# A two-model transformer forward pass on one core: what each stage's first turn asks for, and when

**Profile.** The page is one execution under the profiler, slowest core; times in us unless marked ns, Lnnn a source line. Parts: engine busy times, 40 slices in busy tenths (PEclk is TensorE's granted clock), DMA queues, the critical chain, the costliest instruction groups (busy, mean ns, idle before and its releaser), DMA issues. The chain is left out here.

```text
span 3875.3 us, 49918 instructions
## 1 busy us (share of the span) xinstructions
PE 3779.1 (98%) x19292; PEld 3109.7 (80%) x19292; DVE 2499.8 (65%) x3320; ACT 1510.2 (39%) x2113; POOL 335.9 (9%) x211
## 2 busy tenths in 40 slices
PE   9999999999999999999999999999999999999998
PEld 7988864988988898786498898875887887887886
DVE  7764766657674776575765776576767763467753
ACT  4342431443342433242244334257244542344541
POOL 2410000001320241000000141020000000000000
PEclk9999999999999999999999999999999999999999
DMA  3222220002223222321001222311232222222222
GB/s 132 92 93 98 97 87 1 1 23 109 97 92 104 98 97 91 108 91 65 1 1 49 105 96 86 105 61 28 108 109 87 97 85 91 108 98 88 97 92 81
DMA packets 52734, 314.81 MB, mean 81 GB/s; under 512 B 6638, under 2 KB 7472, under 8 KB 24436
## 3 DMA queue, kind: packets, MB, share of 16 engines
q1 hardware_dynamic: 52596, 312.94, 23.0%
HBM read 308.65 MB, written 2.10 MB: 80 GB/s over the span
## 5 line engine op out<-in xcount | busy, mean ns | idle before, releaser
L145 PE MATMUL bank<-hidden_hi,w_hi 128*128 128x512 f32 (+1 forms) x2400 | 911.9, 380 | 16.9 <-DVEq L374 6.6
L147 PE MATMUL bank<-hidden_hi,w_lo 128*128 128x512 f32 (+1 forms) x2400 | 907.6, 378 | 0.0
L146 PE MATMUL bank<-hidden_lo,w_hi 128*128 128x512 f32 (+1 forms) x2400 | 907.5, 378 | 0.0
L285 DVE TENSOR_TENSOR w_lo<-w_raw,w_hi 128x2048 fp32r<-128x2048 f32 (+1 forms) x238 | 481.1, 2021 | 360.5 <-ACT w_hi L280 360.0
L280 ACT ACTIVATE w_hi<-w_raw 128x2048 fp32r<-128x2048 f32 (+1 forms) x238 | 403.2, 1694 | 556.0 <-PE bank L147 518.9
L145 PEld LDWEIGHTS bank<-hidden_hi,w_hi 128*128 128x128 f32 x2400 | 454.5, 189 | 115.8 <-DVEq L272 16.0
L147 PEld LDWEIGHTS bank<-hidden_hi,w_lo 128*128 128x128 f32 x2400 | 454.1, 189 | 84.1
L146 PEld LDWEIGHTS bank<-hidden_lo,w_hi 128*128 128x128 f32 x2400 | 454.6, 189 | 82.8 <-issue 0.2
L145 PE MATMUL bank<-ffn_act_hi,w_hi 128*128 128x512 f32 x704 | 273.9, 389 | 0.0
L146 PE MATMUL bank<-ffn_act_lo,w_hi 128*128 128x512 f32 x704 | 273.9, 389 | 0.0
L147 PE MATMUL bank<-ffn_act_hi,w_lo 128*128 128x512 f32 x704 | 273.9, 389 | 0.0
(11 more groups left out here) (518 smaller groups left out, 7238.5 us busy)
## 6 DMA issues: line engine op xcount, KB each, us to landing
w_raw<-in_w_gu SPq DMA_DIRECT2D x131, 1024.0 KB, 4.7
w_raw<-in_w_down SPq DMA_DIRECT2D x96, 704.0 KB, 4.0
w_raw<-in_w_in SPq DMA_DIRECT2D x28, 1024.0 KB, 4.7
w_raw<-in_w_xattn SPq DMA_DIRECT2D x24, 1024.0 KB, 4.7
w_raw<-in_w_out SPq DMA_DIRECT2D x8, 1024.0 KB, 5.8
w_raw<-in_w_xattn_o SPq DMA_DIRECT2D x8, 1024.0 KB, 4.7
hyena_dft<-in_c_dft SPq DMA_DIRECT2D x6, 1024.0 KB, 7.5
w_raw<-in_w_qkv SPq DMA_DIRECT2D x6, 1024.0 KB, 4.7
```

The source lines that it names most:

```text
L145: nc.tensor.matmul(out, w_hi, x_hi, start=start, stop=False)
L146: nc.tensor.matmul(out, w_hi, x_lo, start=False, stop=False)
L147: return nc.tensor.matmul(out, w_lo, x_hi, start=False, stop=stop)
L285: nc.vector.tensor_tensor(self.lo[:, slot, 0:width], self.raw[:, slot, 0:width], self.hi[:, slot, 0:width].bitcast(F32), ALU.subtract)\
```

**Starting point.**

| what | value |
|---|---|
| median of three runs | 3866.99 us |
| the profiled execution's own time | 3878.09 us |
| span of its profile | 3875.3 us |
| PE (TensorE matmul) busy | 3779.1 us, 98% |
| DVE (VectorE) busy | 2499.8 us, 65% |
| ACT (ScalarE) busy | 1510.2 us, 39% |
| POOL (GpSimd) busy | 335.9 us, 9% |
| mean granted TensorE clock | 0.986 |
| block ends (line 87) | 23 |

**Task.**

```python
def first_block(x, ...):
    for i in range(DEPTH):                                   # DEPTH = 2, D_MODEL = 1024, D_FF = 2816, SEQ = 512
        x = x + 0.5 * _swiglu(_rmsnorm(x, ffn1_norm[i]), ffn1_w_gate[i], ffn1_w_up[i], ffn1_w_down[i])
        proj = _rmsnorm(x, mix_norm[i]) @ w_in[i]
        ...                                                  # gated delta rule on half the width: o_dn; Hyena on the other: o_hy
        x = x + jnp.concatenate([o_dn, o_hy], axis=-1) @ w_out[i]
        x = x + 0.5 * _swiglu(_rmsnorm(x, ffn2_norm[i]), ffn2_w_gate[i], ffn2_w_up[i], ffn2_w_down[i])
    return _rmsnorm(x, final_norm)

def second_block(x, mem, ...):
    for i in range(DEPTH):
        if i % N_MIXERS == 0:
            x = x + axial_gqa_attention(rmsnorm(x, attn_norm[ia]), ...)
        else:
            x = x + multiscale_pool_mixer(rmsnorm(x, pool_norm[ib]), ...)
        x = x + memory_cross_attention(rmsnorm(x, xattn_norm[i]), rmsnorm(mem, mem_norm[i]), ...)
        x = x + conv_gated_ffn(rmsnorm(x, ffn_norm[i]), ffn_w_up[i], ffn_conv_w[i], ffn_conv_b[i], ffn_w_down[i])
    return rmsnorm(x, final_norm)

def _rmsnorm(x, w):
    y = xf * lax.rsqrt(jnp.mean(xf * xf, axis=-1, keepdims=True) + RMS_EPS)
    return y * w

def _swiglu(h, w_gate, w_up, w_down):
    return (jax.nn.silu(h @ w_gate) * (h @ w_up)) @ w_down

def conv_gated_ffn(h, w_up, conv_w, conv_b, w_down):
    u = h @ w_up
    up = jnp.pad(u, ((0, 0), (1, 1), (0, 0)))
    u = up[:, :-2] * conv_w[0] + up[:, 1:-1] * conv_w[1] + up[:, 2:] * conv_w[2] + conv_b
    gate, val = u[..., :D_FF], u[..., D_FF:]
    return (jax.nn.silu(gate) * val) @ w_down
```

**Patch.** It has seven parts.

1. Every block is made with `no_gpsimd_drain=True`.
2. In a stage's first turn TensorE no longer waits for `w_split` and the banks' semaphore (`pair_pe` with `first` set, and turn 0 of the cross-attention projections).
3. `preload_act_table(ACT.Sqrt)` is issued on ScalarE before the last section of the gated and the convolutional feed-forward stages and at the start of those output stages that have no renorm; in `begin` the first table asked for is Sqrt's.
4. In both feed-forwards the memset of the running sum of squares moves from behind the inverse (first turn) to the point ahead of the down projection.
5. In the first turn, slot 0, both feed-forwards split the next weights ahead of the gate's or the convolution's work.
6. `begin` adds four of the eight squares on VectorE in another order, and GpSimd makes two pair sums and their sum instead of three and one; in the pool mixer the memset comes behind the increment that others wait for.
7. `final_norm` scales six of eight tiles on VectorE; ScalarE weighs the other two, and GpSimd multiplies them by a second copy of the spread inverse.

```diff
@@ Stage.__init__
-        self.block = nc.Block()
+        self.block = nc.Block(no_gpsimd_drain=True)
@@ inverse_dve
-def inverse_dve(dve, nc, m, S, steps):
+def inverse_dve(dve, nc, m, S, steps, clear=True):
     dve.wait_ge(S.sem("rms"), 1)
     refine_rsqrt(nc, steps, m.rb[:, :], m.root[:, :], m.bank[7][:, :], m.sq[:, :])
-    steps.then_wait(nc.vector.memset(m.ssq[:, :], 0.0))
+    if clear:
+        steps.then_wait(nc.vector.memset(m.ssq[:, :], 0.0))
@@ pair_pe
     for slot in slots:
-        pe.wait_ge(S.sem(f"w_split{slot}"), i + base + 1)
-        pe.wait_ge(S.sem(f"{free}{slot}"), i + base + 1)
+        if first is None:
+            pe.wait_ge(S.sem(f"w_split{slot}"), i + base + 1)
+            pe.wait_ge(S.sem(f"{free}{slot}"), i + base + 1)
@@ out_stage, scalar
                 root_act(act, nc, m, S)
+            else:
+                nc.scalar.preload_act_table(ACT.Sqrt)
@@ gated_ffn, scalar
+            split_next(0, 1, UNIT)
             silu(0, 0)
-            split_next(0, 1, UNIT)
             silu(1, 0)
...
             for f in range(9, NF):
                 act_hi(f)
+            nc.scalar.preload_act_table(ACT.Sqrt)
             for d in range(KD):
@@ gated_ffn, vector
-            inverse_dve(dve, nc, m, S, steps)
+            inverse_dve(dve, nc, m, S, steps, clear=False)
...
             scaled_plain(0, 0)
+            ring.split_dve(dve, nc, S, 0, 1)
             gated_plain(0, 0)
-            ring.split_dve(dve, nc, S, 0, 1)
...
             for f in range(9, NF):
                 act_rest(f)
+            steps.then_wait(nc.vector.memset(m.ssq[:, :], 0.0))
             for d in range(KD):
@@ conv_ffn, scalar
-            def turn(i, next_width):
+            def turn(i, next_width, split_first=False):
                 for slot in range(2):
+                    if split_first and slot == 0:
+                        act.wait_ge(S.sem("w_used0"), i + 1)
+                        ring.split_act(act, nc, S, 0, i + 1, next_width)
...
-                    act.wait_ge(S.sem(f"w_used{slot}"), i + 1)
-                    ring.split_act(act, nc, S, slot, i + 1, next_width)
+                    if not split_first or slot:
+                        act.wait_ge(S.sem(f"w_used{slot}"), i + 1)
+                        ring.split_act(act, nc, S, slot, i + 1, next_width)
...
-            with act.Fori(0, turns - 1) as i:
-                turn(i, UNIT)
+            turn(0, UNIT, split_first=True)
+            with act.Fori(0, turns - 2) as i:
+                turn(i + 1, UNIT)
             turn(turns - 1, half_width)
+            nc.scalar.preload_act_table(ACT.Sqrt)
@@ conv_ffn, vector
-            inverse_dve(dve, nc, m, S, steps)
+            inverse_dve(dve, nc, m, S, steps, clear=False)
...
+                    if split_first and slot == 0:
+                        ring.split_dve(dve, nc, S, 0, i + 1, next_width)
...
             turn(turns - 1, half_width)
+            steps.then_wait(nc.vector.memset(m.ssq[:, :], 0.0))
@@ cross_attention, tensor
                 def tiles(turn, slot, n, x_tiles, first=False):
-                    pe.wait_ge(S.sem(f"w_split{slot}"), turn + 1)
+                    if turn:
+                        pe.wait_ge(S.sem(f"w_split{slot}"), turn + 1)
@@ pool_mixer, vector
-            nc.vector.memset(m.ssq[:, :], 0.0).then_inc(S.sem("inverted"), 1)
-            dve.wait_ge(S.sem("inverted"), 1)
+            dve.sem_inc(S.sem("inverted"), 1)
+            steps.then_wait(nc.vector.memset(m.ssq[:, :], 0.0))
@@ begin
-            nc.scalar.activation(m.rtmp[:, 0:1], m.eps[:, :], ACT.Copy)
+            nc.scalar.activation(m.rtmp[:, 0:1], m.eps[:, :], ACT.Sqrt)
...
-            dve.wait_ge(S.sem("squared"), KD)
             dve.wait_ge(S.sem("idle_done"), 1)
-            steps.then_wait(nc.vector.tensor_tensor(m.ssq[:, :], squares[:, 6, :], squares[:, 7, :], ALU.add))
+            for k in range(4, KD, 2):
+                dve.wait_ge(S.sem("squared"), k + 2)
+                sum_ = m.ssq[:, :] if k == 4 else m.sq[:, :]
+                steps.then_wait(nc.vector.tensor_tensor(sum_, squares[:, k, :], squares[:, k + 1, :], ALU.add))
+            steps.then_wait(nc.vector.tensor_tensor(m.ssq[:, :], m.ssq[:, :], m.sq[:, :], ALU.add))
             dve.wait_ge(S.sem("four_added"), 1)
-            steps.then_wait(nc.vector.tensor_tensor(m.ssq[:, :], m.ssq[:, :], pairs[:, 3, :], ALU.add))
-            dve.wait_ge(S.sem("pool_steps"), 3)
             nc.vector.tensor_tensor(m.ssq[:, :], m.ssq[:, :], pairs[:, 2, :], ALU.add).then_inc(S.sem("squares"), 1)
@@ final_norm (BESIDE = 2)
-            nc.tensor.matmul(m.bank[0][:, :], m.ones[:, :], m.root, start=True, stop=True).then_inc(S.sem("spread"), 1)
+            for b in range(2):
+                nc.tensor.matmul(m.bank[b][:, :], m.ones[:, :], m.root, start=True, stop=True).then_inc(S.sem("spread"), 1)
...
             token_root_act(act, nc, m, S)
+            for k in range(KD - BESIDE, KD):
+                c = which * KD + k
+                nc.scalar.activation(m.x[:, k, :], m.x[:, k, :], ACT.Copy, scale=m.final[:, c:c + 1])\
+                    .then_inc(S.sem("x_weighed"), 1)
+            act.wait_ge(S.sem("spread"), 2)
+            nc.scalar.activation(m.rb[:, :], m.bank[1][:, :], ACT.Copy).then_inc(S.sem("spread_out"), 1)
...
+                nc.gpsimd.tensor_tensor(m.x[:, k, :], m.x[:, k, :], m.rb[:, :], ALU.mult).then_inc(S.sem("x_beside"), 1)
...
-            for k in range(KD):
+            for k in range(KD - BESIDE):
```

More of the change, by code:

```diff
@@ L949, in turn @@
                         .then_inc(S.sem(f"act_made{slot}"), 1)
-                    ring.split_dve(dve, nc, S, slot, i + 1, next_width)
+                    if not split_first or slot:
+                        ring.split_dve(dve, nc, S, slot, i + 1, next_width)
                     dve.wait_ge(S.sem(f"act_hi{slot}"), i + 1)
@@ L953, in turn @@
                                             ALU.subtract).then_inc(S.sem(f"act_ready{slot}"), 1)
-            with dve.Fori(0, turns - 1) as i:
-                with steps.loop(i, turns - 1, 6):
-                    turn(i, UNIT)
+            turn(0, UNIT, split_first=True)
+            with dve.Fori(0, turns - 2) as i:
+                with steps.loop(i, turns - 2, 6):
+                    turn(i + 1, UNIT)
             turn(turns - 1, half_width)
+            steps.then_wait(nc.vector.memset(m.ssq[:, :], 0.0))
             for d in range(KD):
@@ L3517, in _ @@
             nc.gpsimd.memset(m.inv_d[:, 3:4], 0.0)
-            for k in range(3):
+            for k in range(2):
                 pool.wait_ge(S.sem("squared"), 2 * k + 2)
@@ L3521, in _ @@
                                                         ALU.add))
-                if k == 1:
-                    nc.gpsimd.tensor_tensor(pairs[:, 3, :], pairs[:, 0, :], pairs[:, 1, :], ALU.add)\
-                        .then_inc(S.sem("four_added"), 1)
+            nc.gpsimd.tensor_tensor(pairs[:, 2, :], pairs[:, 0, :], pairs[:, 1, :], ALU.add)\
+                .then_inc(S.sem("four_added"), 1)
         @S.block.scalar
@@ L3585, in _ @@
             nc.vector.tensor_tensor(m.twice[:, :], m.final[:, 0:KD], m.cols[:, first:first + KD], ALU.mult)
+BESIDE = 2
 def final_norm(nc, m, name, which, out):
@@ L3592, in _ @@
         def _(sp):
-            for k in range(KD):
-                sp.wait_ge(S.sem("x_new"), k + 1)
+            own = KD - BESIDE
+            for k in [*range(own - 2), own, own - 2, own - 1, *range(own + 1, KD)]:
+                sp.wait_ge(*(S.sem("x_new"), k + 1) if k < own else (S.sem("x_beside"), k - own + 1))
                 sp.dma_start(out[:, k, :], m.x[:, k, :]).then_inc(S.sem("stored"), 16)
@@ L3605, in _ @@
             token_root_act(act, nc, m, S)
+            for k in range(KD - BESIDE, KD):
[4 more added lines that the diff above has]
+            nc.scalar.activation(m.rb[:, :], m.bank[1][:, :], ACT.Copy).then_inc(S.sem("spread_out"), 1)
+        @S.block.gpsimd
+        def _(pool):
+            pool.wait_ge(S.sem("spread_out"), 1)
+            for k in range(KD - BESIDE, KD):
+                pool.wait_ge(S.sem("x_weighed"), k - (KD - BESIDE) + 1)
+                nc.gpsimd.tensor_tensor(m.x[:, k, :], m.x[:, k, :], m.rb[:, :], ALU.mult).then_inc(S.sem("x_beside"), 1)
         @S.block.vector
```

**Predicted.** TensorE bounds the kernel (busy 3779.1 of 3875.3 us), so only its idle or half-clock time can pay. Terms 6 + 4.5 + 2 + 1 + 1.3 sum to about 15 us, 20 with a lighter barrier: 3851 us, range 3841 to 3861.

**Effect.** Run time went down by 0.51%.

The changed kernel takes 3850.65 us (median of five runs, 3849.26 to 3853.08), against 3866.99 us before in the same five rounds. The medians lie 16.3 us apart. The ratio is 0.9949, with a 95% interval of 0.9937 to 0.996: 0.5% faster, which is 15 to 24 us. The runs of before scatter more than those of the changed kernel (3864.61 to 3876.37). The profiled execution took 3850.65 us.

A forecast was written before the change was run, and what follows sets the result against it.

The forecast's parts named there:

- First turns: Feed-forwards' first turns: splitting ahead of the gate saves 4.5 us at w_lo; table and memset moved out save about 2.
- 4.5 us for w_lo: Splitting the next weights ahead of the gate takes TensorE's wait for w_lo away: 4.5 us in total, the longest 2.0.
- 2 for ffn_t_lo: VectorE reaches its first gate some 1.8 us sooner, taking about 2 us off TensorE's 4.1 us wait for ffn_t_lo.
- Stage starts: Block ends: TensorE's dropped waits for VectorE's increments save 0.4 us each, 6 in all; the barrier itself stays.
- a lighter barrier: Block ends: if the barrier also lets TensorE run on, the stage-start gain is up to 10 us.
- First block: First block: sums come about 1 us sooner; the half clock after TensorE's pause, costing 2.1 us, is expected to stay.
- The end: Final norm: the 1.28 us table load leaves the chain, counted as 1.3; moving two tiles off VectorE counts nothing more.
- The other side: Preloads and earlier splits delay ScalarE and VectorE, end GpSimd tiles come late; most gain given back, kernel at 3869 us.

**Why the prediction was right.**

**The sum.** The forecast was 3851 us (3841 to 3861) and 0.86 for faster by over 0.2%; the kernel took 3850.65 us. The direction and the total came out, but two terms were mis-sized and made up for each other, so that the total came out this close is in part luck.

**The main cause** is the first turns of the feed-forwards. VectorE makes the inverse of the norm, the first gate and the next weights' rest one after another, and TensorE has to wait where this chain ends late. With the split ahead of the gate, and the Sqrt table and the memset out of the turn, these waits (at w_lo and ffn_t_lo) fell from 8.6 to 2.1 us. With these parts alone undone the kernel took 3864.62 us, 14.0 us more than the changed one, and the waits stood at 10.3 us. This set of parts carries most of the gain; how much of it is idle time and how much clock is known from one trace of each kernel.

**First turns: right in kind, too small.** The forecast gave 4.5 us for w_lo, 2 for ffn_t_lo and 1.3 for the table load at the end, 7.8 in all, against 14.0. The mis-sized step is "about 2 us off the 4.1 us that TensorE waits for ffn_t_lo": 3.6 us went. The order of the split had been counted for w_lo only, and in the timeline it also takes VectorE's own pauses of 0.70 us (for silu) and 1.12 us (for w_hi) away. Of the 4.5 us at w_lo the two waits of 2.0 us went as forecast, but one in an output stage grew. The table load ahead of the pool mixer was overlooked: with the first turns undone TensorE waits 4.6 us there, against 3.6, where a DMA has become the last to arrive. The rest of the 14.0 us is clock: with the first turns undone TensorE was busy for 3767.3 us, against 3762.6 for the same matmuls, and the clock stood at 0.83 over the 10 us at the first ffn_t_lo wait, against 1.00 in the changed kernel and 0.66 before. The forecast left out that a pause removed can take a stretch of half clock with it.

**Stage starts: too large.** The forecast gave "0.4 us each, 6 us in all", and up to 10 with a lighter barrier. The barrier alone was worth nothing (3870.44 us beside 3870.02); it made TensorE's pauses at the starts 13.8 us in total instead of 12.0. From there the dropped waits took them to about 10.2, 1.8 us below before. With the waits put back the kernel took 3855.49 us, 4.8 us more by the medians, with overlapping intervals. The trace shows 3.7 us more at the starts, but no more idle time in all (85.2 us against 85.7): with the waits dropped TensorE waits longer in the attention stage and at w_lo instead. What the kernel with the waits has more is busy time, 7.4 us, of which 6.3 in the attention stage, at a clock of 0.94 against 0.98. So the term was too large, and in these two traces its mechanism does not hold either: the shorter pauses left no less idle time in all.

**First block: near its size.** The forecast gave 1 us for the sooner sums. The end of the first block moved from 22.97 to 22.06 us. It moves between traces too: it stands at 21.8 to 22.8 us in the five with the new sums and at 22.5 to 23.2 in the three with the old ones, about 0.8 us apart on average. The clock behind it stayed low for a while, as forecast, though for less: over 24.0 to 28.4 us it was 0.64 after and 0.51 before, and with only the split's order undone 1.00.

**The end: somewhat too large.** The forecast gave 1.3 us for the table load that leaves the chain. The last stretch went from 13.81 to 12.92 us, 0.9 us less. That the two tiles on GpSimd bring nothing was right: with the sums at the start, the pool mixer's memset and the tiles at the end as before the kernel took 3851.83 us, the same within the spread, and from the spreading matmul to the end of the span it is 10.5 us with the two tiles and 10.3 without.

**The other side** (3869 us, by late preloads and splits) did not come: none of TensorE's waits ends with a table asked for early. Two things did grow. The wait at w_lo in the first output stage after the mixer went from 0.3 to 1.4 us, and TensorE's idle time in the attention stage from 11.8 to 14.6 us.

**What stays open** is how much of the 16 us is clock. The trace of before has the clock at 0.94 in the attention stage and the changed kernel's 0.98, a difference of 6.0 us in TensorE's busy time (182.60 and 176.64). With the first turns undone it was 0.98 as well, so this is not the first turns' doing. With TensorE's waits at the stage starts put back it was 0.94 again (182.89 us), but with only the barrier changed, and so the same waits in place, 0.96 (178.31 us). The dropped waits may be the cause, or it comes by chance; the profiled execution of before was 11 us above its median. Behind TensorE's waits at w_lo of about 2 us the clock fell in some cases and not in others, even in one trace (behind 1.97 us and not behind 1.99).

**What to carry to other kernels.**

When TensorE is busy for 98% of the time, look at the first turn of each stage: what VectorE and ScalarE do there in series, and whether work that TensorE will need next stands behind work that waits for another engine. Two parts that shorten one chain add up until the wait is gone, so the undoing of each by itself (4.1 and 4.9 us by the medians) shows less than the undoing of both (14.0). A wait dropped on TensorE is worth only what the barrier before it and the waits behind it leave: price it against both, and compare the idle time of the whole span and not only the pauses at the starts.

**What the runs showed of the hardware that was not expected.**

**VectorE and GpSimd slow each other.** GpSimd sums parts of the weights (128x512 each) while VectorE makes the rests of its own sums. In the first feed-forward three VectorE subtractions of 128x1024 took 5.70 us in all while GpSimd summed, and 3.50 in the third feed-forward of the first model, where GpSimd began later, at 1297.13 us. The next four operations, of 128x256 each, took 5.82 us there, since GpSimd summed during all of them; in the first feed-forward they took 3.73, two of them while it summed and two after it. Timeline of DVE, before, in the two stages, then the single operations of these two lines (times, duration min/median/max in ns, first and last start):

```profile
49.02 5.70 DVE L781 TENSOR_TENSOR ffn_sum_lo<-ffn_sum_raw,ffn_sum_hi 128x1024 fp32r<-128x1024 f32 x3 [1.20 <-ACT ffn_sum_hi L646]
54.64 3.73 DVE L785 SCALAR_TENSOR_TENSOR ffn_sum_lo<-ffn_sum_raw,cols,ffn_sum_hi 128x256 fp32r<-128x256 f32 x4
...
1294.46 3.50 DVE L781 TENSOR_TENSOR ffn_sum_lo<-ffn_sum_raw,ffn_sum_hi 128x1024 fp32r<-128x1024 f32 x3 [1.20 <-ACT ffn_sum_hi L646]
1297.87 5.82 DVE L785 SCALAR_TENSOR_TENSOR ffn_sum_lo<-ffn_sum_raw,cols,ffn_sum_hi 128x256 fp32r<-128x256 f32 x4
```

```profile
L781 DVE TENSOR_TENSOR ffn_sum_lo<-ffn_sum_raw,ffn_sum_hi x12: 1216/1222/2317, 49.0 to 2183.9; 128x1024 fp32r<-128x1024 f32 x12
L785 DVE SCALAR_TENSOR_TENSOR ffn_sum_lo<-ffn_sum_raw,cols,ffn_sum_hi x16: 471/1508/1526, 54.6 to 2187.3; 128x256 fp32r<-128x256 f32 x16
```

So an operation of 128x256 takes 0.47 us alone and 1.51 beside GpSimd's sums, and one of 128x1024 1.22 alone and up to 2.32. GpSimd's sum took 2.16 us beside the large ones and 1.35 beside the small. With only the split's order undone the three subtractions took 6.81 us, and TensorE's wait at ffn_t_lo 3.9. The Trainium skill, page "SBUF — State Buffer", section "SBUF: two separate sides", says that VectorE's operations with two SBUF inputs and GpSimd's that read SBUF take turns at a shared pair of ports, each for a whole instruction; these rows agree, with 2.2 and 3.3 us lost by VectorE at the three subtractions (5.70 and 6.81 us against 3.50) and 1.04 us at each small operation beside a sum.

**A table load costs its own length.** The load that stood ahead of the root in the first feed-forward took 1.28 us, and VectorE's pause before its reciprocal went from 2.42 to 1.20 us without it, so 1.22 us. The Trainium skill, page "ScalarE: Activation LUTs", section "What ACT_TABLE_LOAD costs", gives 1283 ns and a drain of 1380 ns behind it; the load agrees, the drain does not show here, where the activation started 1.29 us after the load did.

**The semaphore form of the barrier is no cheaper.** It made TensorE's pause at a stage start 0.12 us longer on average (13.8 against 12.0 us over 15), with the same waits behind it.
